# Down products of ten feed-forward pairs as seven block products

### Which function is being tuned?

```python
def _swiglu(x, w_gate, w_up, w_down):
    return (jax.nn.silu(x @ w_gate) * (x @ w_up)) @ w_down

# SEQ = 1024, D_MODEL = 1024, D_FF = 2816, float32
x = _layernorm(ALPHA * x + 0.5 * _swiglu(x, ffn1_w_gate[l], ffn1_w_up[l], ffn1_w_down[l]),
               ln1_g[l], ln1_b[l])
mix = _hybrid_mixer(x, w_in[l], ...)
x = _layernorm(ALPHA * x + mix, ln2_g[l], ln2_b[l])
m = _layernorm(mem, mem_ln_g[l], mem_ln_b[l])
x = _layernorm(ALPHA * x + _cross_attention(x, m, ...), ln3_g[l], ln3_b[l])
x = _layernorm(ALPHA * x + 0.5 * _swiglu(x, ffn2_w_gate[l], ffn2_w_up[l], ffn2_w_down[l]),
               ln4_g[l], ln4_b[l])
```

### What was edited?

In pairs 0 to 9 the down product, hidden (two halves of 512 tokens by two chunks) times down weights (two chunks by two halves of 512 columns), is done as seven block products. Each is a stage of four PSUM banks with three matmuls each: 84 matmuls in place of 96. Parts of the sum over pairs are kept apart, in two sums of 512x512 in DRAM. Three stages (P2, P4, P3) go on in banks of the stage before, and VectorE adds these to X (12 additions a pair in place of 16). The banks of P1, P7, P5 and P6 are copied by ScalarE to four SBUF tiles (ADDEND), and GpSimd issues an accumulating transfer of 256 KB for each into one of these sums: 16 a pair. The lower right quarter of X is set aside in DRAM as the start of one sum; its room in SBUF holds the raw down weights. GpSimd forms the sums of weights (four operations a pair) and the low parts of seven operands (before: four); VectorE forms four sums of hidden values a pair; seven units a pair pass the ring in place of four. In the last pair the down product is as before, and the two DRAM sums are loaded and folded into X with 12 additions on VectorE during its up product.

The norm of the memory tokens applies gain and bias after the transposes, from two small loads, in place of two loads broadcast to 128 partitions; loads of x wait for the first key weights. Filler work of a later stage (one gate, two pool outputs) is done in another order. E1 and U4 are gone; U2 and the destination hold the partial sums.

```diff
+SEVENS = PAIRS - 1
+D_P1, D_P2, D_P7, D_P4, D_P5, D_P3, D_P6 = range(7)
+D_COPIED = (D_P1, D_P7, D_P5, D_P6)
+D_ADDED = (D_P2, D_P4, D_P3)
+RAW_B22, RAW_B12, RAW_B11, RAW_B21 = range(4)
+D_SUM = {D_P7: RAW_B22, D_P4: RAW_B21, D_P5: RAW_B12, D_P6: RAW_B11}
...
+        D_BANK = {D_P1: (4, 5, 6, 7), D_P2: (4, 5, 6, 7), D_P7: (1, 2, 3, 4), D_P4: (1, 2, 3, 4),
+                  D_P5: (5, 6, 7, 1), D_P3: (5, 6, 7, 1), D_P6: (2, 3, 4, 5)}
+        D_OPERAND = {D_P1: (h_block(HH, 0, 0), A11L[:, :]), D_P2: (h_block(HH, 0, 1), A12L[:, :]),
+                     D_P7: (h_block(HH, 1, 0), h_block(HL, 0, 0)), D_P4: (h_block(HH, 1, 1), h_block(HL, 1, 1)),
+                     D_P5: (h_block(HH, 0, 0), h_block(HL, 1, 0)), D_P3: (h_block(HH, 0, 1), h_block(HL, 0, 1)),
+                     D_P6: (h_block(HH, 1, 0), S2L[:, :])}
+        D_SOURCE = {D_P1: h_block(HF, 0, 0), D_P2: h_block(HF, 0, 1), D_P7: h_block(HF, 0, 0), D_P4: h_block(HF, 1, 1),
+                    D_P5: h_block(HF, 1, 0), D_P3: h_block(HF, 0, 1), D_P6: S2F[:, :]}
+        D_TARGET = {D_P2: (0, 0), D_P4: (4, 0), D_P3: (0, 1)}
...
+        v_sum = nc.dram_tensor("v_sum", [P, 4, HALF], F32, kind="Internal").ap()
+        quad_sum = nc.dram_tensor("quad_sum", [P, 4, HALF], F32, kind="Internal").ap()
...
+            def load_raw(j):
+                if j:
+                    sp.wait_ge(down_ready, stage_count(j - 1, D_P6))
+                else:
+                    sp.wait_ge(h_sums, H_SCALED)
+                    sp.dma_start(quad_sum, QUAD).then_inc(raw_in, 16)
+                    sp.wait_ge(raw_in, RAW_BASE + 16)
+                for i, (c, n) in ((RAW_B22, (1, 1)), (RAW_B12, (0, 1)), (RAW_B11, (0, 0)), (RAW_B21, (1, 0))):
+                    row = j * 256 + c * P
+                    sp.dma_start(DRAW[i].rearrange("p k t -> p (k t)"),
+                                 wd[row:row + P, n * 512:(n + 1) * 512]).then_inc(raw_in, 16)
+            def load_sums():
+                sp.wait_ge(down_ready, stage_count(SEVENS - 1, D_P6))
+                for done in added:
+                    sp.wait_ge(done, 64 * SEVENS)
+                for t in range(4):
+                    sp.dma_start(ADDEND[t][:, :], v_sum[:, t, :]).then_inc(raw_in, 16)
+                sp.dma_start(QUAD, quad_sum).then_inc(raw_in, 16)
...
+            for t in range(MT):
                 sp.dma_start(MEMX[:, t, :], mem_v[:, t, :]).then_inc(mem_in[t], 16)
-                sp.dma_start(dst[:, :], row.broadcast_to([P, D])).then_inc(loaded, 16)
             sp.dma_start(MASK[:, M_ID, :], a["masks"][:, M_ID, :]).then_inc(mask_in, 16)
+            sp.dma_start(MEMGB[:, 0, :], a["mem_ln_g"]).then_inc(gamma_in, 16)
+            sp.dma_start(MEMGB[:, 1, :], a["mem_ln_b"]).then_inc(beta_in, 16)
...
+            sp.wait_ge(kw_in[0], 16)
             for q in range(X_PAIRS):
...
+                        if m % 2:
+                            if j < SEVENS:
+                                load_raw(j)
+                            else:
+                                load_sums()
                         sp.wait_ge(w_lo, weight_pos(m - 1, I_P4) + 1)
                         load_gate_up(m, 1)
-                for n in range(2):
-                    for c in range(2):
-                        load_down(j, n, c)
+                if j < SEVENS:
+                    load_unit(seven_pos(j, D_P1), j, 0, 0, dw_in[0])
+                    load_unit(seven_pos(j, D_P2), j, 0, 1, dw_in[1])
+                    load_unit(seven_pos(j, D_P3), j, 1, 1, b22_in)
...
-            def down(j):
-                for n in range(2):
-                    pe.wait_ge(w_lo, down_pos(j, n, 1) + 1)
-                    for t in range(NT):
-                        if n == 0 and t % 4 == 0:
-                            pe.wait_ge(h_lo, 4 * j + 3 + t // 4)
-                        q = Q_FFN1 + 16 * j + 8 * n + t
-                        pe.wait_ge(tile_read, q + 1)
-                        down_tile(j, t, n, q)
+            def down_stage(j, i):
+                u = seven_pos(j, i) % UNITS
+                hi, lo = D_OPERAND[i]
+                wh, wl = (w[u][:, :, :].rearrange("p k t -> p (k t)") for w in (UH, UL))
+                pe.wait_ge(w_lo, seven_pos(j, i) + 1)
+                pe.wait_ge(h_lo, 7 * j + i + 1)
+                opens = i not in D_ADDED
+                for t in range(4):
+                    tok = slice(t * P, (t + 1) * P)
+                    out = PS[:, D_BANK[i][t], :]
+                    if not opens:
+                        pe.wait_ge(copied, copy_count(j, D_COPIED[D_ADDED.index(i)], t))
+                    elif i == D_P1:
+                        if j == 0:
+                            pe.wait_ge(tile_read, x_group(3, 6) + 5)
+                        elif t == 0:
+                            pe.wait_ge(copied, copy_count(j - 1, D_P6, 3))
+                            pe.wait_ge(down_read, add_count(j - 1, D_P3, 3))
+                    elif i == D_P7:
+                        if t < 3:
+                            pe.wait_ge(combined, 5 * (2 * j + 2))
+                        else:
+                            pe.wait_ge(down_read, add_count(j, D_P2, 0))
+                    elif i == D_P5:
+                        pe.wait_ge(down_read, add_count(j, D_P2, t + 1) if t < 3 else add_count(j, D_P4, 0))
+                    else:
+                        pe.wait_ge(down_read, add_count(j, D_P4, t + 1) if t < 3 else add_count(j, D_P3, 0))
+                    mm(out, hi[:, tok], wh, start=opens, stop=False, skip_group_check=True)
+                    mm(out, hi[:, tok], wl, start=False, stop=False, skip_group_check=True)
+                    mm(out, lo[:, tok], wh, start=False, stop=True, skip_group_check=True).then_inc(down_ready, 1)
...
+                        if m % 2 == 0:
+                            pe.wait_ge(down_read, add_count(m // 2 - 1, D_P3, 3))
...
+                            pe.wait_ge(copied, copy_count(m // 2 - 1, D_P6, 0))
...
+                            pe.wait_ge(copied, copy_count(m // 2 - 1, D_P6, 1))
...
-                    down(j)
+                    for i in range(7):
+                        down_stage(j, i)
...
+            def sum_hi(j, i):
+                act.wait_ge(h_sums, h_summed(j, {D_P7: 1, D_P5: 3, D_P3: 4, D_P6: 2}[i]))
+                if i != D_P7:
+                    act.wait_ge(down_ready, stage_count(j, {D_P5: D_P1, D_P3: D_P2, D_P6: D_P7}[i]))
+                op(D_OPERAND[i][0], D_SOURCE[i], ACT.Copy).then_inc(h_hi, 1)
+            def copy_out(j, i):
+                n = 4 * j + D_COPIED.index(i)
+                for t in range(4):
+                    act.wait_ge(down_ready, stage_count(j, i) - 3 + t)
+                    if n:
+                        act.wait_ge(added[t], 16 * n)
+                    op(ADDEND[t][:, :], PS[:, D_BANK[i][t], :], ACT.Copy, scale=-1.0 if i in (D_P7, D_P6) else 1.0)\
+                        .then_inc(copied, 1)
...
+                    copy_out(j, D_P1)
+                    weight_hi(seven_pos(j, D_P1) + AHEAD)
+                    sum_hi(j, D_P5)
+                    weight_hi(seven_pos(j, D_P2) + AHEAD)
+                    sum_hi(j, D_P3)
+                    copy_out(j, D_P7)
+                    weight_hi(seven_pos(j, D_P7) + AHEAD)
+                    sum_hi(j, D_P6)
+                    weight_hi(seven_pos(j, D_P4) + AHEAD)
+                    copy_out(j, D_P5)
+                    weight_hi(seven_pos(j, D_P5) + AHEAD)
+                    weight_hi(seven_pos(j, D_P3) + AHEAD)
+                    copy_out(j, D_P6)
+                    weight_hi(seven_pos(j, D_P6) + AHEAD)
...
+            def down_weight_sums(j):
+                pool.wait_ge(raw_in, RAW_BASE + 16 + 64 * (j + 1))
+                b22, b12, b11, b21 = (DRAW[i][:, :, :] for i in (RAW_B22, RAW_B12, RAW_B11, RAW_B21))
+                tt(b22, b22, b12, ALU.add).then_inc(t_sums, 1)
+                tt(b12, b12, b11, ALU.add).then_inc(t_sums, 1)
+                pool.wait_ge(t_sums, T_BASE + 4 * j + 2)
+                tt(b11, b11, b22, ALU.add).then_inc(t_sums, 1)
+                pool.wait_ge(t_sums, T_BASE + 4 * j + 3)
+                tt(b21, b21, b11, ALU.add).then_inc(t_sums, 1)
+            def operand_lo(j, i):
+                pool.wait_ge(h_hi, 7 * j + {D_P1: 2, D_P2: 3, D_P7: 4, D_P4: 4, D_P5: 5, D_P3: 6, D_P6: 7}[i])
+                if i == D_P1:
+                    pool.wait_ge(w_lo, weight_pos(2 * j + 1, I_P7) + 1)
+                elif i == D_P2:
+                    pool.wait_ge(w_lo, weight_pos(2 * j + 1, I_P3) + 1)
+                else:
+                    pool.wait_ge(h_sums, h_summed(j, {D_P7: 2, D_P4: 3, D_P5: 3, D_P3: 4, D_P6: 4}[i]))
+                hi, lo = D_OPERAND[i]
+                tt(lo, D_SOURCE[i], hi.bitcast(F32), ALU.subtract).then_inc(h_lo, 1)
...
+            def add_out(j, i):
+                to = v_sum if i in (D_P1, D_P6) else quad_sum
+                for t in range(4):
```

(149 more changed lines are left out.)

230 lines of the change are left out of this document (128 added, 102 removed).

### What did one profiled run look like?

The page is one execution under the profiler, slowest core; times in us unless marked ns, Lnnn a source line. Parts: engine busy times, 40 slices in busy tenths (PEclk is TensorE's granted clock), DMA queues, the critical chain, the costliest instruction groups (busy, mean ns, idle before and its releaser), DMA issues.

```text
span 1219.0 us, 14891 instructions; the slowest of 8 cores (1192.8 to 1219.0 us)
## 1 busy us (share of the span) xinstructions
PE 1176.7 (97%) x5856; PEld 966.7 (79%) x5856; DVE 743.3 (61%) x1171; ACT 424.3 (35%) x712; POOL 151.1 (12%) x141
## 2 busy tenths in 40 slices
PE   6999999999999999999999998999999999999996
PEld 6888888888888888888888877688876786488885
DVE  5565656565656565656666659665891233247886
ACT  3543232323131413131414124357224222045763
POOL 2320000101010101010101028303101000000000
PEclk9999999999999999999999999999988888899999
DMA  8842020202121212121212141111196222999993
GB/s 258 243 108 79 27 83 22 87 19 85 30 75 35 70 34 70 35 70 35 70 35 70 34 119 35 32 38 35 42 275 211 70 70 69 290 301 314 284 285 131
DMA packets 91365, 130.23 MB, mean 107 GB/s; under 512 B 4896, under 2 KB 65952, under 8 KB 91168
## 3 DMA queue, kind: packets, MB, share of 16 engines
q1 hardware_dynamic: 89632, 127.19, 35.7%
q10 hardware_dynamic: 1664, 2.10, 0.5%
HBM read 126.65 MB, written 2.62 MB: 106 GB/s over the span
## 4 chain that ended last, share of the span: by engine, by line
PE 89%; DVE 5%; DMA 3%; ACT 1%; issue 0%; SPq 0%; ACTq 0%; POOL 0%; DVEq 0%
PE PS L794 11%; PE PS L797 11%; PE PS L796 11%; PE PS L720 9%; PE PS L722 9%; PE PS L721 9%; PE PS L1022 4%; PE PS L941 4%; PE PS L1268 2%; PE PS L1270 2%; PE PS L1269 2%; PE PS L936 2%; PE PS L1236 1%; PE PS L1211 1%; DMA RING<-in_ffn_w_up 1%; DMA RING<-in_w_in 1%
## 5 line engine op out<-in xcount | busy, mean ns | idle before, releaser
L794 PE MATMUL PS<-XBh,UH 128*128 128x512 f32 x616 | 240.0, 390 | 1.2 <-DVE UL L1999 1.2
L796 PE MATMUL PS<-XBl,UH 128*128 128x512 f32 x616 | 239.7, 389 | 0.0
L797 PE MATMUL PS<-XBh,UL 128*128 128x512 f32 x616 | 239.7, 389 | 0.0
L720 PE MATMUL PS<-UH,HH 128*128 128x512 f32 x352 | 137.6, 391 | 4.7 <-DVE X L1979 3.2
L722 PE MATMUL PS<-UH,HL 128*128 128x512 f32 x352 | 137.0, 389 | 0.0
L721 PE MATMUL PS<-UL,HH 128*128 128x512 f32 x352 | 137.0, 389 | 0.0
L794 PEld LDWEIGHTS PS<-XBh,UH 128*128 128x128 f32 x616 | 115.6, 188 | 26.2 <-DVE UL L1999 2.2
L797 PEld LDWEIGHTS PS<-XBh,UL 128*128 128x128 f32 x616 | 115.6, 188 | 24.1
L796 PEld LDWEIGHTS PS<-XBl,UH 128*128 128x128 f32 x616 | 115.6, 188 | 23.9
L1780 POOL TENSOR_TENSOR HL<-HF,HH 128x512 fp32r<-128x512 f32 x44 | 57.0, 1294 | 596.1 <-ACT HH L1420 596.1
L2012 DVE TENSOR_TENSOR X<-X,PS 128x512 f32<-128x512 f32 x144 | 97.2, 686 | 50.3 <-PE PS L722 48.4
(11 more groups left out here) (300 smaller groups left out, 2019.6 us busy)
## 6 DMA issues: line engine op xcount, KB each, us to landing
RING<-in_w_in SPq DMA_DIRECT2D x6, 2048.0 KB, 17.5
GR<-in_ffn_w_gate SPq DMA_DIRECT2D x22, 512.0 KB, 4.9
GR<-in_ffn_w_up SPq DMA_DIRECT2D x22, 512.0 KB, 4.7
UF<-in_ffn_w_down SPq DMA_DIRECT2D x44, 256.0 KB, 2.6
RING<-in_ffn_w_gate SPq DMA_DIRECT2D x11, 1024.0 KB, 15.2
RING<-in_ffn_w_up SPq DMA_DIRECT2D x11, 1024.0 KB, 15.4
RING<-in_ffn_w_down SPq DMA_DIRECT2D x5, 2048.0 KB, 16.5
KW<-in_xa_wk SPq DMA_DIRECT2D x4, 1024.0 KB, 10.1
```

Of the source, the lines that this page charges most:

```text
L720: mm(out, lh, rh, start=(i == 0), stop=False)
L794: mm(out, UH[u][:, k, :], XBh[operand][:, k, :], start=(opens and k == 0), stop=False, skip_group_check=True)
L796: mm(out, UH[u][:, k, :], XBl[operand][:, k, :], start=False, stop=False, skip_group_check=True)
L797: last = mm(out, UL[u][:, k, :], XBh[operand][:, k, :], start=False, stop=(k == 3), skip_group_check=True)
```

### How long did it take before?

| what | value |
|---|---|
| time, median of 3 runs | 1220.66 us |
| profiled execution, its time | 1220.77 us |
| its span on the slowest core | 1219.0 us |
| TensorE busy | 1176.7 us, 97% of the span |
| VectorE, ScalarE, GpSimd busy | 743.3, 424.3, 151.1 us |
| chain that ended last: TensorE, VectorE, DMA | 89%, 5%, 3% |
| TensorE waiting on VectorE ahead of the down products, all pairs | 3.2 us |
| first 88 us: DMA share, rate | 0.73, 205 GB/s |
| identity mask (needed by the first transposes), its transfer in the chain | 9.37 us, from 2.59 us on |
| 128x512 hidden remainder on GpSimd, one | 1,294 ns |
| 128x512 split of weights on VectorE, on ScalarE, one | 687 ns, 627 ns |

### What was predicted before the run?

TensorE was taken to bound the feed-forward layer. From 1220.7 us, 27 for matmuls and 3 at the start came off, 13 for pair losses and 1 around the first and last pair were added: about 1205 us, between 1188 and 1230.

### Did it help?

Run time went up by 14.8%.

The changed kernel takes 1402.26 us (median of 5 runs) against 1220.66 us; the ratio is 1.148, 95% interval 1.144 to 1.151. In a second measurement on another chip it was 1.148 again (1.144 to 1.152).

The account below looks back on a forecast made before the run.

Parts of the forecast that it names:

- the matmuls removed: In the ten pairs' down products, 12 fewer matmuls a pair, all on the path: 120 x 0.227 = 27 us gained.
- VectorE and GpSimd: In a pair's 19.1 us down part, VectorE's 27 operations need 18.4 us, or 20.5 if four sums overlap GpSimd's eleven operations.
- the loss of 1.3 us a pair: Around the seven stages, VectorE's overlapped sums and late transfer landings stop TensorE: 1.3 us a pair, 13 us in all.
- The strongest way to the other side: Three hand-overs a pair each stall TensorE 1.5 us: 45 us lost for 30 gained, about 1236 us; over 2% slower: 0.12.
- The start: At the kernel's start, two broadcast loads gone ahead of a 9.37 us wait for the identity mask: 2 to 4 us gained.

### Why was the prediction wrong?

I predicted 1205 us, 1% faster; the kernel took 1402.26 us, 15% slower. The main cause is the DMA engine time of the accumulating transfers: 2.07 us of all 16 DMA engines for each 256 KB, 33 us a pair, produced within stages planned for 19 us. With nine of the ten pairs' transfers left out, and all other work but their issues kept, the ratio fell from 1.148 to 1.0215. With plain stores of the same bytes (0.81 us each) it fell to 1.041. A second cause, the order of the loads, accounts for 5.7 points while those transfers are there.

- **What was right: the matmuls removed.** 120 matmuls at 0.227 us were to give 27 us. The changed kernel ran 120 fewer (2,520 instead of 2,640 in the ten pairs). How much of their time can be kept is told below, under VectorE and GpSimd.
- **The step that failed: the loss of 1.3 us a pair.** I priced the transfers by the 2.6 us landing of one plain load and asked only whether one landing came late. An accumulating transfer landed after 8.2 us, and I never added up the engine time of sixteen. They fill the engines: share 1.02 over 34 us of one pair, at 129 GB/s. The loss was 17 us a pair net, about 20 us before the saving. That the accumulating transfers, and not the copies or sums around them, make up most of it is what the two kernels above show.
- **Where it lands.** Half of TensorE's long waits were for copies whose buffers had not been read yet (61 us), half for the first up product's weights (64 us), which come late because ScalarE's splits stand behind those copies. Sending the same transfers from a constant block, so that no copy waits, did not help (1.131): the up weights then landed after 17.3 us instead of 8.4 us and TensorE waited 122 us for them. The hand-over is thus only one form of the shortage.
- **A second cause I had not seen: the order of the loads.** The change puts four raw down loads (and in the first pair a 1 MB store and a wait) ahead of the up weights in the same queue. Turned round, the ratio fell from 1.148 to 1.091. It costs 12 us at the start and 4.9 us a pair while the engines are full. The Trainium skill ("DMA: Bandwidth & Descriptors", rules for kernel authors) says that issuing from several engines gives no more bandwidth, since they share the same 16 DMA engines. The up weights (SyncE's queue) slowed by GpSimd's transfers, 4.7 to 8.4 and 17.3 us, agree with it.
- **The strongest way to the other side** that I named, three hand-overs a pair stalling 1.5 us each, had the right place but about a quarter of the size (45 us of stalls against some 200; 1236 us). It left out two things: that a late split delays the next pair's weights, and the clock. The 172 us lost in the ten pairs are 123 us of idle time and 76 us of slower matmuls (0.43 instead of 0.23 us apart behind a wait, granted clock 0.50), less the 27 us saved.
- **VectorE and GpSimd** were my main worry, with 1.3 us a pair set aside for them and the landings. All their new work but GpSimd's issues of the transfers stays in the kernel without transfers and with the order turned, and that kernel equals the one before (0.998 on the slowest core of one die). With the transfers in pair 0 only, a later pair took 59.0 us at granted clock 1.00 where its 252 matmuls need 57.1: 1.9 us a pair lost, 0.8 us gained on the 59.8 before. So the estimate was 0.6 us too low even without the landings. GpSimd's remainder of a 128x512 block, priced at the 1.29 us of before, took 2.2 us on average in the changed kernel and 1.5 us with plain stores.
- **The start.** 2 to 4 us were to come from the two broadcast loads. The mask did arrive earlier (first transposes at 7.1 to 8.9 us on the eight cores instead of 11.4 to 13.8 us), but the later stages took the time back: the layer's first weight sums came at 83.8 to 87.4 us instead of 82.9 to 87.8 us. Nothing was gained, and what took it back was not looked for.

The Trainium skill ("Collectives: The Full Stack", the bandwidth ceiling) says of the reduce-scatter of a ring collective, whose adding is done in the DMA engines, that it needs two source reads per chunk and so about halves the rate against a copy. Here, with transfers of a kernel and no collective, the factor was 2.07 / 0.81 = 2.6 in engine time, with 22,784 packets against 12,800. The direction agrees; that the second read is the reason was not tested.

Open: where all of the 27 us goes without transfers. On one chip, at granted clock 1.00, 0.8 of 2.7 us a pair stayed. On another, with no transfers and the order turned, a pair took 60.4 us and the granted clock within the pairs was 0.94 to 0.97; over the whole span it was 0.950 against 0.964 to 0.969 before on the same core, which over 1220 us is by estimate about 20 us of TensorE time. Whether the added work of the other engines brings the lower clock about was not tried.

### What carries over to other kernels?

Price a transfer by the time that it takes of all DMA engines, not by one landing, and add it up over the stretch in which it is issued: 16 x 2.07 us do not fit into 19 us, whatever the buffers do. An accumulating transfer isn't a free addition; here VectorE's addition of the same 128x512 tile took 0.69 us of an engine with room, the transfer 2.07 us of a resource that the weight loads need. Where stages come in bursts, do that sum for the burst and for the whole round: here the round would have had room (33 + 11 of 57 us), the burst had none. In a queue that works in order, put the load whose consumer comes first ahead of those that can wait.

### What did the runs show of the hardware?

- An accumulating transfer of 256 KB from SBUF to DRAM took 2.07 us of the 16 DMA engines (127 GB/s), a plain one from the same buffers and queue 0.81 us (324 GB/s), an accumulating one of 128 KB 1.19 us.
- With up to four in flight the median landing was 8.2 us, with up to sixteen 16.5 us, and a 512 KB load from another queue rose from 4.7 to 17.3 us.
- An accumulating transfer went in more packets than a plain store (22,784 against 12,800 for 41.95 MB), yet loads in still smaller packets (95,584 for 137.16 MB) moved at 300 GB/s of engine time.
- After 14 us in which TensorE was busy for 8.4 us, its granted clock was 0.50 (the lower level, 1.2 GHz) for about 5 us of dense matmuls; over the ten pairs the mean was 0.89 against 1.00.
- GpSimd was busy for 0.86 us with most issues of an accumulating transfer, at most for 1.89 us.
